# The second expert table's rows gathered as two half rows, the second half 64 partitions away

## The chip, the cores and the metric

The kernel runs on the eight cores of one Trainium2 chip. Each core does the whole block for its own 32 of the 256 tokens, without talking to the others. The time of a run is the device time of the slowest core in microseconds (us); the result is the median of several runs. A profile shows one execution, and below it is read on the slowest core, core 2, unless another is named.

## What is computed

The block is one transformer-like layer: an input normalization, a pooling branch and a differential attention branch, a projection, a normalization, and then the part that this change touches, a retrieval of single-neuron experts from two tables of 16,384 rows of 2,048 floats (8 KB):

```python
ids = jnp.take_along_axis(cidx, pos, axis=-1)     # 8 heads x 16 experts for each token
gates = jax.nn.softmax(vals, axis=-1)
...
    ug = jnp.take(u_tab, ib, axis=0)              # rows of the first table
    vg = jnp.take(v_tab, ib, axis=0)              # rows of the second table
    h = jnp.einsum('td,tkd->tk', xb, ug)
    a = (jax.nn.gelu(h.astype(jnp.float32), approximate=False) * gb).astype(xb.dtype)
    return jnp.einsum('tk,tkd->td', a, vg)
```

The output is `layer_norm(ALPHA * x + f + e)`, where `f` is this sum over experts and `e` a gated embedding. Everything is float32.

## The kernel before

The kernel is written by hand, engine by engine: each engine has its own program, and semaphores order them. Nothing is scheduled by a planner, so the order of the code is the order on each engine.

All weights and all table rows pass through one ring of 15 slots in SBUF (`RING`, 128 partitions x 8 KB a slot). `STREAM` lists the units in order: 131 dense weight tiles of 1 MB, then 32 row tiles `("u", j)` of the first table and 32 row tiles `("vexp", j)` of the second. GpSimd (POOL) starts all of these but the first three transfers. Before each, `wait_slot` makes it wait until the unit 15 places earlier has been used. A row tile is one indirect DMA, a gather: partition p of the slot receives the row whose number stands in partition p of one column of an index table.

A core has 32 tokens x 8 heads x 16 experts = 4,096 (token, expert) pairs, 128 partitions x 32 tiles. An expert that several pairs name is fetched once only: a pair that is not the first to name its expert gets a row number past the end of the table, and the gather skips it (`bounds_check`). For the second table, `VIDS` holds these numbers; TensorE has moved each row number to the partition 64 away (lines 840 to 843), so that a whole row lies in the slot half opposite to where the same pair's row of the first table lay.

The end of the program runs like this. VectorE (DVE) multiplies each row tile of the first table with the tokens (line 1331), with a second, smaller product between two of them (line 1321). When all 32 tiles are done, the hidden values go through the gelu on ScalarE (ACT), and DVE folds them into `WHICH` (line 1361). TensorE (PE) then turns `WHICH` into the weights by 128 small matmuls (line 881), 4 for each token, whose stationary operand takes the four strips of 32 partitions in the order `n ^ 2`: the weights are moved by 64 partitions, as the rows are. ACT copies one half of the tokens out of PSUM into `SEL`, DVE the other (line 1365). Then `quad` (line 537) multiplies each row tile of the second table by `SEL`: four matmuls, one for each 512 columns, each into its own strip of 32 partitions. After the last tile come the final normalization (lines 1177 to 1192) and the store.

The gathers of the first table start at line 510, those of the second at line 520.

Of the kernel before, what the change touches and what calls it, by code (L numbers as in the profile page):

```python
# [171 lines left out]
def hybrid_block_kernel(nc, a, out):  # L172
    with ExitStack() as ctx:
# [67 lines left out]
        SLOT = sb("own_slot", [P, TILES])  # L241
        VIDS = sb("second_table_rows", [P, TILES], U32)
        UIDS = sb("first_table_rows", [P, TILES], U32)
# [34 lines left out]
        PXT = XT.rearrange("p k (h q) -> p k h q", h=2)  # L278
        SEL = part(XT[:, :, :], "p k s -> p (k s)", 0, TILES, T)
        WHICH = part(XT[:, :, :], "p k s -> p (k s)", TILES * T, T, TILES)  # L280

# [130 lines left out]
        vrows_ready = sem("vrows_ready")  # L412
        vrows_swapped = sem("vrows_swapped")
        earlier_mm = sem("earlier_mm")
        lent_ready = sem("lent_ready")
# [20 lines left out]
        def slot_of(unit):  # L436
            return AT[unit] % SLOTS
# [10 lines left out]
        def wait_unit(eng, unit):  # L448

            s = slot_of(unit)  # L450
            if unit[0] in ("u", "vexp"):
                first = next(n for n in range(DENSE, len(STREAM)) if n % SLOTS == s)
                eng.wait_ge(expert_in[s], 16 * ((AT[unit] - first) // SLOTS + 1))
            else:
                loads = AT[unit] // SLOTS + 1 - (s < FIRST_TILES)
                if loads:
                    eng.wait_ge(raw_in[s], 16 * loads)
                else:
                    eng.wait_ge(first_in[s], 16)
# [14 lines left out]
        def _(pool):  # L474
# [40 lines left out]

            pool.wait_ge(rows_ready, 1)
            for j in range(TILES):
                n = AT["vexp", j]
                wait_slot(pool, n)
                pool.indirect_dma_start(  # L520
                    RING[:, n % SLOTS, :], None, a["peer_v"],
                    bass.IndirectOffsetOnAxis(ap=VIDS[:, j:j + 1], axis=0),
                    bounds_check=EXPERTS - 1, oob_is_err=False,
                ).then_inc(expert_in[n % SLOTS], 16)


        @block.tensor
        def _(pe):
# [348 lines left out]
            for t in range(T):  # L877
                if t % TOPK == 0:
                    pe.wait_ge(which_ready, t // TOPK + 1)
                for n in range(NQ):  # L880
                    r = mm(PS[n * T:(n + 1) * T, SEL_BANKS[t // TOPK], (t % TOPK) * TILES:(t % TOPK + 1) * TILES],
                           SPREADS[t // TOPK][:, t % TOPK, (n ^ 2) * T:((n ^ 2) + 1) * T], WHICH[:, t, :],
                           start=True, stop=True, skip_group_check=True)
# [4 lines left out]
            for j in range(TILES):  # L888
                quad(("vexp", j), SEL[:, j, :], EXPERT_BANK, False, j == TILES - 1)
            ln_stats(1)  # L890
# [3 lines left out]
        def _(act):  # L894
# [116 lines left out]
            for n in range(2):  # L1011
# [7 lines left out]
            copy(SEL[:, :, 0:TOPK].rearrange("p j t -> p t j"),  # L1019
                 PS[:, SEL_BANKS[0], :].rearrange("p (t j) -> p t j", t=TOPK)).then_inc(sel_act, 1)  # L1020
            nc.scalar.preload_act_table(ACT.Sqrt)
            std_of(4)
# [3 lines left out]
        def _(dve):  # L1026
# [258 lines left out]
            dve.wait_ge(vrows_swapped, 1)  # L1285
            v.tensor_copy(VIDS[:, :], PS[:, OWNER_BANK, SWAP_ROWS:SWAP_ROWS + TILES]).then_inc(rows_ready, 1)
            dve.wait_ge(earlier_mm, 1)
# [71 lines left out]
            for n in range(2):  # L1359
# [5 lines left out]
            v.tensor_copy(SEL[:, :, TOPK:T].rearrange("p j t -> p t j"),  # L1365
                          PS[:, SEL_BANKS[1], :].rearrange("p (t j) -> p t j", t=TOPK)).then_inc(sel_dve, 1)
            dve.wait_ge(unit_done, USED["vexp", TILES - 1])
            layer_norm(1, PS[:, EXPERT_BANK, :], LN_OUT, out_ready)
# [59 lines left out]
```

## Time and profile before

| | us |
|---|---|
| median of 3 runs | 610.91 (609.92 to 611.45) |
| the profiled execution | 611.75 |
| its span on the slowest core (core 2) | 609.9 |
| spans of the other cores | 604.3 to 608.4 |
| TensorE busy (matmuls), of the span | 421.8 (69%) |
| VectorE busy | 183.8 (30%) |
| GpSimd busy | 170.6 (28%) |
| moved by DMA | 199.99 MB, mean 328 GB/s |

The span runs from the first to the last instruction on a core. The time of the execution is the slowest core's span and the 1.85 us around it. A busy share says how long an engine worked, not whether anything waited for it. The DMA share of a stretch is how long, on average, the core's 16 DMA engines were moving packets.

### The profile page before, as it was taken

What the parts mean: (1) busy time and instruction counts of PE and PEld (TensorE: products, weight loads), DVE (VectorE), ACT (ScalarE), POOL (GpSimd) and SP (SyncE); (2) the same over time, 40 slices, a digit from 0 to 9 for tenths busy, and PEclk for the clock granted to TensorE, in tenths of its full rate; (3) what the DMA queues carried; (4) which work ended last, traced back from release to release, by engine and by line L of the source; (5) the groups of instructions that cost most, each with busy time, mean ns of one, the idle gap of its engine ahead of it and who ended that gap; (6) DMA issues with size and microseconds to landing.
All of it is one profiled execution on the core that took longest, in us unless ns stands there. A gap on an engine that the chain in (4) does not pass through costs nothing.

```text
span 609.9 us, 6796 instructions; the slowest of 8 cores (604.3 to 609.9 us)
## 1 busy us (share of the span) xinstructions
PE 421.8 (69%) x2912; PEld 150.0 (25%) x2912; DVE 183.8 (30%) x358; ACT 60.6 (10%) x128; POOL 170.6 (28%) x201
## 2 busy tenths in 40 slices
PE   0399999998668965656666566687555666365665
PEld 0333367675413351011002002121300101220001
DVE  2510000000021310000002004757999999600002
ACT  0202010000212202100002001550200000100000
POOL 4021111212111121112111111320587789335100
PEclk9997989999967985557556556595567666578667
DMA  8999999999999999999999999999999999999991
GB/s 238 339 332 344 342 332 348 336 338 343 335 333 348 336 344 339 325 342 342 342 341 340 329 340 331 342 334 347 333 318 336 342 343 340 333 326 339 343 316 67
DMA packets 29645, 199.99 MB, mean 328 GB/s; under 512 B 4924, under 2 KB 5196, under 8 KB 5328
## 3 DMA queue, kind: packets, MB, share of 16 engines
q0 software_dynamic: 27648, 193.71, 93.7%
q1 hardware_dynamic: 864, 5.51, 2.9%
q10 hardware_dynamic: 1104, 0.35, 0.3%
q8 instruction: 23, 0.38, 0.2%
q14 instruction: 6, 0.05, 0.0%
HBM read 206.92 MB, written 0.26 MB: 340 GB/s over the span
## 4 chain that ended last, share of the span: by engine, by line
DMA 50%; PE 29%; issue 11%; DVE 7%; ACT 1%; POOL 1%; ACTq 1%; DVEq 0%; POOLq 0%
DMA ring<-in_peer_v,second_table_rows 12%; PE ps L537 7%; DMA ring<-in_battn 7%; DMA ring<-in_pleg 7%; DMA ring<-in_gate 7%; DMA ring<-in_wout 6%; DMA ring<-in_wq 6%; PE ps L618 6%; DMA ln_in_cols<-in_ln_in 4%; PE ps L591 3%; DVE x_rows L1331 3%; PE ps L716 3%; PE ps L594 2%; PE ps L551 1%; PE ps L635 1%
## 5 line engine op out<-in xcount | busy, mean ns | idle before, releaser
L537 PE MATMUL ps<-ring,x_t 128*32 128x512 f32 x480 | 91.2, 871 | 47.4 <-DVE bias L1321 26.2
L1331 DVE SCALAR_TENSOR_TENSOR x_rows<-ring,x_rows 128x2048 f32<-128x2048 f32 x32 | 73.2, 2288 | 0.7
L537 PE MATMUL ps<-ring,probs 128*32 128x512 f32 x256 | 50.2, 882 | 29.3 <-DMA ring<-in_pleg 14.4
L520 POOL DMA_INDIRECT ring<-in_peer_v,second_table_rows x32 | 50.0, 1562 | 34.0 <-PE ps L537 20.1
L618 PE MATMUL ps<-x_t,ring 128*128 128x256 f32 x256 | 57.3, 382 | 2.9 <-DMA ring<-in_k 2.9
L510 POOL DMA_INDIRECT ring<-in_peer_u,first_table_rows x24 | 42.9, 1789 | 35.3 <-DVE first_table_rows L1299 24.2
L618 PEld LDWEIGHTS ps<-x_t,ring 128*128 128x128 f32 x256 | 48.0, 190 | 15.1 <-DMA ring<-in_k 4.8
L537 PE MATMUL ps<-ring,own_t 128*32 128x512 f32 x256 | 39.3, 713 | 8.9 <-DMA ring<-in_gate 8.9
L537 PEld LDWEIGHTS ps<-ring,x_t 128*32 128x32 f32 x480 | 13.6, 133 | 122.7 <-DVE bias L1321 61.6
L537 PE MATMUL ps<-ring,k_t 128*32 128x512 f32 x128 | 27.9, 973 | 15.9 <-DMA ring<-in_wout 15.9
L1177 DVE BATCH_NORM_STATS2 bn<-ps 128x6 f32<-128x512 f32 x2 | 1.4, 698 | 110.9 <-PE ps L537 110.9
L483 POOL DMA_DIRECT2D ring<-in_gate x32 | 16.9, 527 | 57.8 <-PE ps L618 22.7
L591 PE MATMUL ps<-ring,x_t 128*32 128x512 f32 x128 | 25.3, 656 | 0.0
L565 PE MATMUL ps<-identity,x_rows 128*128 128x128 f32 x32 | 7.3, 423 | 24.5 <-DVE x_rows L1060 21.7
L537 PEld LDWEIGHTS ps<-ring,probs 128*32 128x32 f32 x256 | 6.6, 132 | 68.6 <-DMA ring<-in_wq 32.5
L537 PE MATMUL ps<-ring,ya_t 128*32 128x512 f32 x64 | 15.5, 1061 | 9.4 <-DMA ring<-in_battn 9.4
L483 POOL DMA_DIRECT2D ring<-in_wout x16 | 8.4, 527 | 46.2 <-PE ps L537 38.9
L483 POOL DMA_DIRECT2D ring<-in_wq x16 | 8.4, 527 | 42.4 <-PE ps L537 42.4
L1106 DVE COPY k_t<-ps 128x512 f32<-128x512 f32 x2 | 1.3, 684 | 62.4 <-PE ps L618 62.4
L1321 DVE SCALAR_TENSOR_TENSOR bias<-ps,x 128x512 f32<-128x512 f32 x28 | 19.2, 687 | 0.4
L483 POOL DMA_DIRECT2D ring<-in_pleg x16 | 8.4, 528 | 37.8 <-PE ps L537 33.5
L594 PE MATMUL ps<-ring,x_t 128*32 128x512 f32 x64 | 17.4, 625 | 0.0
(255 smaller groups left out, 400.3 us busy)
## 6 DMA issues: line engine op xcount, KB each, us to landing
ring<-in_gate POOLq DMA_DIRECT2D x32, 1024.0 KB, 38.8
ring<-in_wout POOLq DMA_DIRECT2D x16, 1024.0 KB, 44.2
ring<-in_wq POOLq DMA_DIRECT2D x16, 1024.0 KB, 44.2
ring<-in_pleg POOLq DMA_DIRECT2D x16, 1024.0 KB, 44.1
ring<-in_poolq POOLq DMA_DIRECT2D x13, 1024.0 KB, 35.7
ring<-in_k POOLq DMA_DIRECT2D x8, 1024.0 KB, 30.6
ring<-in_bpool POOLq DMA_DIRECT2D x8, 1024.0 KB, 30.7
ring<-in_v POOLq DMA_DIRECT2D x8, 1024.0 KB, 44.9
```

Source lines behind the costliest of these rows:

```text
L483: pool.dma_start(RING[:, n % SLOTS, :], source(*STREAM[n])).then_inc(raw_in[n % SLOTS], 16)
L510: pool.indirect_dma_start(RING[:, n % SLOTS, :], None, a["peer_u"], bass.IndirectOffsetOnAxis(ap=rows, axis=0), bounds_check=EXPERTS - 1, ...
L520: pool.indirect_dma_start(RING[:, n % SLOTS, :], None, a["peer_v"], bass.IndirectOffsetOnAxis(ap=VIDS[:, j:j + 1], axis=0), bounds_check=E ...
L537: r = mm(PS[n * T:(n + 1) * T, bank, :], stationary, RING[:, s, n * QW:(n + 1) * QW], start=start, stop=stop, skip_group_check=True)
L551: r = mm(PS[hm * T:(hm + 1) * T, BIAS_BANK, hh * S:(hh + 1) * S], TT[:, NQ * hh + hm, LEAD - NQ * g:LEAD - NQ * g + T], OHC[:, :, LEAD - N ...
L565: r = turn(PS[:, g % 4, (k % 2) * S + tt * P:(k % 2) * S + (tt + 1) * P], X[:, tt, k * P:(k + 1) * P], IDENT)
L591: mm(PS[strip * T:(strip + 1) * T, POOL_BANK, :], XT[:, k, tokens], w[:, n * QW:(n + 1) * QW], start=first, stop=last, skip_group_check=True)
L594: r = mm(PS[n * T:(n + 1) * T, Q_BANK, :], XT[:, k, OWN], w[:, (2 + n) * QW:(3 + n) * QW], start=first, stop=last, skip_group_check=True)
L618: r = mm(PS[:, K_BANKS + h // 2, (h % 2) * S:(h % 2 + 1) * S], RING[:, slot_of(unit), c:c + VD], XT[:, k, :], start=(k == 0 and h % 2 == 0 ...
L716: r = mm(PS[:, PX_BANKS + n % 2, :], PTA[:, hh, kt, :], X[:, kt, c * QW:(c + 1) * QW], start=(kt == 0), stop=(kt == NT - 1))
L1321: v.scalar_tensor_tensor(out=BIAS[:, :, :].rearrange("p h k -> p (h k)"), in0=PS[:, LENT_BANKS[k % 2], :], scalar=1.0, in1=X1[:, :], op0=A ...
L1331: v.scalar_tensor_tensor(out=PRODUCT, in0=RING[:, slot_of(unit), :], scalar=1.0, in1=XREP, op0=ALU.mult, op1=ALU.mult, accum_out=H[:, j:j ...
```

## The change

Each row tile of the second table is now fetched by two gathers. The table is seen as 32,768 half rows of 4 KB. The first gather writes the first 1,024 columns of the slot; its row numbers are twice the row number of the pair in the same partition. The second gather writes the other 1,024 columns; its row numbers are twice the row number of the pair 64 partitions away, plus one. Skipped pairs stay skipped in both. GpSimd waits for the slot once, ahead of the first of the two, and both count on the slot's semaphore.

The weights follow the rows. The first 1,024 columns need the weights in their own partitions, the others need them moved by 64. So TensorE makes the weights unmoved, with 64 matmuls of 64 rows in place of 128 of 32, ACT and DVE copy them into `SEL` as before, and then copy them once more, the two partition halves crossed, into `CROSSED`. Ahead of the first row tile, TensorE also waits for these copies. Two of the four matmuls of a tile use `SEL`, two use `CROSSED`.

```diff
-        VIDS = sb("second_table_rows", [P, TILES], U32)
+        VIDS = [sb(f"second_table_rows{half}", [P, TILES], U32) for half in range(2)]
...
+        CROSSED = part(XT[:, :, :], "p k s -> p (k s)", 2 * TILES * T, TILES, T)
...
                 wait_slot(pool, n)
-                pool.indirect_dma_start(
-                    RING[:, n % SLOTS, :], None, a["peer_v"],
-                    bass.IndirectOffsetOnAxis(ap=VIDS[:, j:j + 1], axis=0),
-                    bounds_check=EXPERTS - 1, oob_is_err=False,
-                ).then_inc(expert_in[n % SLOTS], 16)
+                for half in range(2):
+                    columns = slice(half * D // 2, (half + 1) * D // 2)
+                    pool.indirect_dma_start(
+                        RING[:, n % SLOTS, columns], None, a["peer_v"].rearrange("e (h c) -> (e h) c", h=2),
+                        bass.IndirectOffsetOnAxis(ap=VIDS[half][:, j:j + 1], axis=0),
+                        bounds_check=2 * EXPERTS - 1, oob_is_err=False,
+                    ).then_inc(expert_in[n % SLOTS], 16)
...
             for j in range(TILES):
-                quad(("vexp", j), SEL[:, j, :], EXPERT_BANK, False, j == TILES - 1)
+                unit = ("vexp", j)
+                wait_unit(pe, unit)
+                if j == 0:
+                    pe.wait_ge(crossed_act, 1)
+                    pe.wait_ge(crossed_dve, 1)
+                for n in range(NQ):
+                    weights = SEL if n < 2 else CROSSED
+                    r = mm(PS[n * T:(n + 1) * T, EXPERT_BANK, :], weights[:, j, :],
+                           RING[:, slot_of(unit), n * QW:(n + 1) * QW], start=False, stop=(j == TILES - 1),
+                           skip_group_check=True)
+                r.then_inc(unit_done, 1)
...
-            v.tensor_copy(VIDS[:, :], PS[:, OWNER_BANK, SWAP_ROWS:SWAP_ROWS + TILES]).then_inc(rows_ready, 1)
+            v.tensor_scalar(VIDS[0][:, :], ROWF, 2.0, None, ALU.mult).then_inc(rows_ready, 1)
+            v.tensor_scalar(VIDS[1][:, :], PS[:, OWNER_BANK, SWAP_ROWS:SWAP_ROWS + TILES], 2.0, 1.0,
+                            ALU.mult, ALU.add).then_inc(rows_ready, 1)
```

On GpSimd, at the end of its program, the last gathers of the first table are followed by those of the second. Before:

```order
L510 DMA ring<-in_peer_u,first_table_rows 128x2048 [waits unit_done,dots_done] x17
L520 DMA ring<-in_peer_v,second_table_rows 128x2048 [waits unit_done,dots_done,rows_ready]
L520 DMA ring<-in_peer_v,second_table_rows 128x2048 [waits unit_done,dots_done] x10
L520 DMA ring<-in_peer_v,second_table_rows 128x2048 [waits dots_done] x4
L520 DMA ring<-in_peer_v,second_table_rows 128x2048 [waits unit_done] x17
```

Now, with the two index tables told apart:

```order
L514 DMA ring<-in_peer_u,first_table_rows 128x2048 [waits unit_done,dots_done] x17
L526 DMA ring<-in_peer_v,second_table_rows0 128x1024 [waits unit_done,dots_done,rows_ready]
L526 DMA ring<-in_peer_v,second_table_rows1 128x1024
L526 DMA ring<-in_peer_v,second_table_rows0 128x1024 [waits unit_done,dots_done]
L526 DMA ring<-in_peer_v,second_table_rows1 128x1024
```

The 32 gathers have become 64; of each pair only the first waits.

On TensorE, between the last product with the first table (`hidden`) and the first row tile of the second. Before (`x_t` is the tensor that holds `WHICH` and `SEL`; `spare` and `k_t` hold the spread matrices):

```order
L819 MATMUL ps<-identity,hidden 32x32 x3
L881 MATMUL ps<-x_t,spare 32x32 [waits which_ready]
L881 MATMUL ps<-x_t,spare 32x32 x63
L881 MATMUL ps<-x_t,k_t 32x32 [waits which_ready]
L881 MATMUL ps<-x_t,k_t 32x32 x63
L537 MATMUL ps<-ring,x_t 32x512 [waits expert_in13,sel_dve,sel_act]
L537 MATMUL ps<-ring,x_t 32x512 x3
```

Now:

```order
L825 MATMUL ps<-identity,hidden 32x32 x3
L888 MATMUL ps<-x_t,spare 64x32 [waits which_ready]
L888 MATMUL ps<-x_t,spare 64x32 x31
L888 MATMUL ps<-x_t,k_t 64x32 [waits which_ready]
L888 MATMUL ps<-x_t,k_t 64x32 x31
L903 MATMUL ps<-ring,x_t 32x512 [waits crossed_act,expert_in13,crossed_dve,sel_dve,sel_act]
L903 MATMUL ps<-ring,x_t 32x512 x3
```

Half of the small matmuls are gone, and the first row tile waits for two more copies. On ACT and on DVE each, two copies of 64 partitions stand behind the one into `SEL`; they are the same on both engines, so DVE's rows stand for both. Before:

```order
L1361 TENSOR_TENSOR x_t<-x_t,expert_weight_t 128x512 [waits dve_self]
L1361 TENSOR_TENSOR x_t<-x_t,expert_weight_t 128x512
L1365 COPY x_t<-ps 128x16x32 [waits sel_mm]
L1177 BN_STATS bn<-ps 128x6 [waits unit_done]
L1178 BN_AGGR mean_var<-bn 128x2 [waits dve_self]
```

Now:

```order
L1385 TENSOR_TENSOR x_t<-x_t,expert_weight_t 128x512 [waits dve_self]
L1385 TENSOR_TENSOR x_t<-x_t,expert_weight_t 128x512
L1389 COPY x_t<-ps 128x16x32 [waits sel_mm]
L1392 COPY x_t<-ps 64x16x32 x2
L1199 BN_STATS bn<-ps 128x6 [waits unit_done]
```

The new pair of copies is the last work of DVE before the final normalization.

## Rows read from the trace of the kernel before

**Rows 1.** Spans and granted TensorE clocks, three of the eight cores.

```profile
core 2: 609.9 us, clock 0.740
...
core 4: 608.4 us, clock 0.743
core 5: 604.3 us, clock 0.746
```

**Rows 2.** Core 2 in stretches: length, busy PE to POOL, clock, DMA share, GB/s.

```profile
530.00:560.00 30.00, 18.11 (x356) 6.62 (x344) 1.14 (x2) 2.40 (x2) 12.16 (x13) 0.84 0.99 326
560.00:580.00 20.00, 13.26 (x64) 1.66 (x64) 0.00 (x0) 0.00 (x0) 4.65 (x5) 0.59 1.00 343
580.00:590.00 10.00, 5.61 (x32) 0.76 (x32) 0.00 (x0) 0.00 (x0) 0.00 (x0) 0.67 0.99 338
590.00:602.00 12.00, 10.22 (x52) 1.37 (x48) 0.00 (x0) 0.00 (x0) 0.00 (x0) 0.57 0.44 167
598.00:600.00 2.00, 2.00 (x16) 0.34 (x8) 0.00 (x0) 0.00 (x0) 0.00 (x0) 0.50 0.16 66
```

**Rows 3.** TensorE from the weights to the last row tile: start, us, what, [idle before].

```profile
529.58 1.93 PE L881 MATMUL ps<-x_t,spare 128*32 128x32 f32 x128 [1.82 <-DVE x_t L1361]
...
537.77 0.65 PE L881 MATMUL ps<-x_t,k_t 128*32 128x32 f32 x29 [5.12 <-issue]
539.58 10.15 PE L537 MATMUL ps<-ring,x_t 128*32 128x512 f32 x80 [1.16 <-issue]
...
553.05 1.07 PE L537 MATMUL ps<-ring,x_t 128*32 128x512 f32 x8 [1.48 <-DMA ring<-in_peer_v,second_table_rows]
...
597.27 5.41 PE L537 MATMUL ps<-ring,x_t 128*32 128x512 f32 x32 [0.23 <-DMA ring<-in_peer_v,second_table_rows]
```

**Rows 4.** GpSimd: gathers of the second table in order of time.

```profile
486.51 2.08 POOL L520 DMA_INDIRECT ring<-in_peer_v,second_table_rows  x1 [0.73 <-issue]
488.90 2.52 POOL L520 DMA_INDIRECT ring<-in_peer_v,second_table_rows  x1 [0.30 <-issue]
491.72 2.52 POOL L520 DMA_INDIRECT ring<-in_peer_v,second_table_rows  x1 [0.30 <-issue]
...
528.54 0.99 POOL L520 DMA_INDIRECT ring<-in_peer_v,second_table_rows  x1 [0.30 <-issue]
542.33 0.99 POOL L520 DMA_INDIRECT ring<-in_peer_v,second_table_rows  x1 [12.80 <-PE ps L537]
...
557.12 0.99 POOL L520 DMA_INDIRECT ring<-in_peer_v,second_table_rows  x1 [0.30 <-issue]
...
568.76 0.99 POOL L520 DMA_INDIRECT ring<-in_peer_v,second_table_rows  x1 [1.42 <-PE ps L537]
```

**Rows 5.** VectorE: two products beside those gathers, the last product, the copy.

```profile
491.09 2.29 DVE L1331 SCALAR_TENSOR_TENSOR x_rows<-ring,x_rows 128x2048 f32<-128x2048 f32 x1
...
493.31 0.69 DVE L1321 SCALAR_TENSOR_TENSOR bias<-ps,x 128x512 f32<-128x512 f32 x1
...
525.08 2.29 DVE L1331 SCALAR_TENSOR_TENSOR x_rows<-ring,x_rows 128x2048 f32<-128x2048 f32 x1
...
538.46 1.01 DVE L1365 COPY x_t<-ps 128x512 f32<-128x512 f32 x1 [8.34 <-PE ps L881]
```

**Rows 6.** ScalarE: its copy into `SEL`.

```profile
531.59 1.12 ACT L908 ACTIVATE x_t<-ps 128x512 f32<-128x512 f32 x1 [3.01 <-PE ps L881]
```

**Rows 7.** VectorE: the index copy, ns min/median/max, first and last start.

```profile
L1286 DVE CAST second_table_rows<-ps x1: 184/184/184, 423.9 to 423.9; 128x32 uint32<-128x32 f32 x1
```

**Rows 8.** DMA queues (packets, MB, share of 16 engines) and issues (us to landing).

```profile
q0 software_dynamic: 27648, 193.71, 93.7%
...
q10 hardware_dynamic: 1104, 0.35, 0.3%
...
ring<-in_peer_v,second_table_rows POOLq DMA_INDIRECT x32, 31.8
...
out<-probs_t SPq DMA_DIRECT2D x1, 256.0 KB, 2.0
```

More of the change, by code:

```diff
@@ L413, in hybrid_block_kernel @@
         vrows_swapped = sem("vrows_swapped")
+        crossed_act = sem("crossed_act")
+        crossed_dve = sem("crossed_dve")
         earlier_mm = sem("earlier_mm")
@@ L451, in wait_unit @@
             if unit[0] in ("u", "vexp"):
-                first = next(n for n in range(DENSE, len(STREAM)) if n % SLOTS == s)
-                eng.wait_ge(expert_in[s], 16 * ((AT[unit] - first) // SLOTS + 1))
+                gathers = sum(2 if STREAM[n][0] == "vexp" else 1
+                              for n in range(DENSE, AT[unit] + 1) if n % SLOTS == s)
+                eng.wait_ge(expert_in[s], 16 * gathers)
             else:
@@ L514, in _ @@
                 ).then_inc(expert_in[n % SLOTS], 16)
-            pool.wait_ge(rows_ready, 1)
+            pool.wait_ge(rows_ready, 2)
             for j in range(TILES):
@@ L879, in _ @@
                     pe.wait_ge(which_ready, t // TOPK + 1)
-                for n in range(NQ):
-                    r = mm(PS[n * T:(n + 1) * T, SEL_BANKS[t // TOPK], (t % TOPK) * TILES:(t % TOPK + 1) * TILES],
-                           SPREADS[t // TOPK][:, t % TOPK, (n ^ 2) * T:((n ^ 2) + 1) * T], WHICH[:, t, :],
+                for n in range(2):
+                    half = slice(n * HALF, (n + 1) * HALF)
+                    r = mm(PS[half, SEL_BANKS[t // TOPK], (t % TOPK) * TILES:(t % TOPK + 1) * TILES],
+                           SPREADS[t // TOPK][:, t % TOPK, half], WHICH[:, t, :],
                            start=True, stop=True, skip_group_check=True)
@@ L1020, in _ @@
                  PS[:, SEL_BANKS[0], :].rearrange("p (t j) -> p t j", t=TOPK)).then_inc(sel_act, 1)
+            for half in range(2):
+                r = copy(CROSSED[half * HALF:(half + 1) * HALF, :, 0:TOPK].rearrange("p j t -> p t j"),
+                         PS[(1 - half) * HALF:(2 - half) * HALF, SEL_BANKS[0], :]
+                         .rearrange("p (t j) -> p t j", t=TOPK))
+            r.then_inc(crossed_act, 1)
             nc.scalar.preload_act_table(ACT.Sqrt)
@@ L1366, in _ @@
                           PS[:, SEL_BANKS[1], :].rearrange("p (t j) -> p t j", t=TOPK)).then_inc(sel_dve, 1)
+            for half in range(2):
+                r = v.tensor_copy(CROSSED[half * HALF:(half + 1) * HALF, :, TOPK:T].rearrange("p j t -> p t j"),
+                                  PS[(1 - half) * HALF:(2 - half) * HALF, SEL_BANKS[1], :]
+                                  .rearrange("p (t j) -> p t j", t=TOPK))
+            r.then_inc(crossed_dve, 1)
             dve.wait_ge(unit_done, USED["vexp", TILES - 1])
```

## The prediction

> **What bounds the kernel now.** I read the stretches of the end first. From 530 to 590 us the 16 DMA engines are busy 99 to 100% of the time at 326 to 343 GB/s, while no other engine is busy throughout [rows 2]. So what ends the kernel is the moving of bytes, and the change moves the same bytes. Next I read where this stops. From 590 to 602 us the share falls to 0.44, and from 598 to 600 only 0.16 of the engines still move [rows 2]: some have emptied their queues while a few still carry their part of the last tiles. TensorE shows who waits: from 553.05 each tile's matmuls start on a DMA, and the last four tiles run from 597.27 to 602.68 [rows 3]. The rest of the span, 602.7 to 609.9, is the final normalization and the store, which the change leaves alone. Last I read the cores: the slowest takes 609.9 us, the fastest 604.3 [rows 1]. The time is the slowest core's, so the last engine of that core decides.
>
> A property of these engines matters below. With all of them busy, one gets 343 / 16 = 21.4 GB/s; from 598 to 600 us one busy engine gets 66 / (0.16 x 16) = 25.8 [rows 2]. So a shared limit, not the engine, sets the rate while all are busy, and an engine has about 20% to spare.
>
> **The index tables.** Two small DVE operations stand for one of 184 ns [rows 7]. That delays the chain behind them by some 0.2 us, which the queued transfers hide: a gather of the second table lands 31.8 us after its issue [rows 8]. Nothing.
>
> **Twice the gathers on GpSimd.** A gather takes 0.99 us with 0.30 between two where nothing hinders it, as at 557.12. Beside DVE's products it takes 2.52, and one gather follows another every 2.82 us [rows 4]: the one of 491.72 starts inside the 2.29 us product of 491.09 and ends at 494.24, with the short product of 493.31, so one gather gets through for each pair of products [rows 4, 5]. Work through the 64 gathers. From 486.5 to 517 there are 12 in place of 12 tiles, so six tiles. From there to the end of the products at 527.4, I count six more between the shorter pieces. The other 46 follow at 1.29 us each from 528.6, and the last ends at about 528.6 + 46 x 1.29 - 0.3 = 587.6, where it was 569.8. Tile 28 (counted from 0) is issued by about 580, and its matmuls before start at 597.27. The last bytes need some 3.5 us after the last issue: 2.0 from issue to landing, taken from the store of 256 KB [rows 8], and 1.5 for half a megabyte at 343 GB/s. That is 591.1 against a last landing near 601.6. So 10.5 us of cover remain, and **the term is 0**. GpSimd's idle 12.80 us [rows 4] is what pays for it. The engines that are ahead may run dry for a moment; they are the ones that idle after 590 anyway, and the others then get more of the shared rate. If the cover went, each 0.1 us more on a gather would cost 4.6 us.
>
> **The new waits on TensorE.** The weights take 529.58 to 538.42, of which 5.12 us is a gap that the profile puts down to nothing [rows 3]. The other 3.7 us are halved, about -1.9. Behind them two copies of 64 partitions each are added on DVE, at most 1.01 us each [rows 5], and two on ACT, at most 1.12 each [rows 6], which run while DVE still waits. So the first row tile starts between 2 us earlier and 2 us later than 539.58. Queued behind that wait are all 128 matmuls of the table; GpSimd waits for them from tile 15 on. Tile 15 is now gather 31, at about 528.6 + 12 x 1.29 = 544, where tile 0 is done by 541; and the first ten tiles run in 10.15 us, after which TensorE waits for DMA [rows 3]. **The term is 0**; without that cover it would be -2 to +2.
>
> **More packets.** 27,648 packets of the queue are exactly 192 transfers x (128 rows + 16 completions) [rows 8]; 32 more transfers add 4,608. What a packet costs apart from its bytes comes from two queues. One of q10 takes 0.003 x 16 x 609.9 us / 1,104 = 26.5 ns for 317 bytes, one of q0 0.937 x 16 x 609.9 us / 27,648 = 331 ns for 7,006 [rows 8]. The straight line through both leaves 12 ns. 4,608 x 12 ns / 16 = 3.5 us is the upper end. The lower end is 0, because an engine has 20% to spare while all are busy; fewer bytes are not moved, so no gain. I stand near the lower end: the cost shows where engines run alone, the last 12 us of the 84 that 28.7 MB take at 340 GB/s (3,508 rows of the second table on core 2, counted from the inputs by the kernel's rule). 3.5 x 12 / 84 = **+0.5 us**.
>
> **Who carries what.** A gather skips the pairs whose expert another pair has fetched, so partitions carry unequal numbers of rows. A pair of partitions 64 apart carries the same bytes before and after; only its division changes, from all of the partner's rows to half of one's own and half of the partner's. Neither direction is favoured by that, so **the term is 0**, and the bounds are wide. Below: what core 2 moves after 590 us, 167 GB/s x 12 us = 2.0 MB, would take 5.9 us if all engines shared it at 338 GB/s [rows 2], so perfect division ends the transfers at 595.9, -5.7. Above: the cores are eight such divisions, and they lie 5.6 us apart [rows 1]; the slowest of eight new ones may lie half of that higher, +2.8. The Trainium skill, "DMA: Bandwidth & Descriptors", section "The descriptor swizzle", says which partitions an engine writes: 8 x (partition >> 6) + ((partition >> 2) & 7). By that and the inputs, core 2's most loaded engine goes from 470 rows of both tables to 466.5, and core 5's from 460 to 468.5; at 0.32 to 0.38 us a row (8 KB at 25.8 or 21.4 GB/s) core 2 gains 1.1 to 1.3 us, core 5 loses about 3 and still ends below it, and the sum would be 1.2 us lower. No row of this trace names the engines.
>
> **The sum.** 611.75 for the profiled execution (609.9 and 1.85 around it) + 0.5 = 612.25. The median lies 0.84 below that execution: 611.4.
>
> **Rivals.**
> 1. *GpSimd becomes the bound (slower).* It decides from 1.29 + 10.5 / 46 = 1.52 us from gather to gather. At 1.6 the time grows by 46 x 0.08 = 3.7 us: 615.1. For it: beside DVE a gather has taken 2.52 [rows 4]. Against: DVE does next to nothing from 539.5 to 602 [rows 2, 5].
> 2. *Packets cost in full (slower).* +3.5 in place of +0.5: 614.4. It holds if the shared limit counts packets, not bytes. Against: an engine alone is 20% quicker.
> 3. *The division happens to favour the last engines (faster).* Half of the bound, -2.9 + 0.5: 608.5.
> 4. *It happens to go against them (slower).* +2.8 + 0.5: 614.2.
> 5. *Every transfer pays in line.* If each of the 32 added ones held up the stream by the 2.0 us of the store [rows 8], 64 us: 675. Against: tiles follow each other with a DMA share of 1.00 [rows 2]. The same skill page, section "Anatomy of one DMA", gives about 2.0 us of fixed cost to each transfer and its rules ask for 1 MB or more in each, which speaks against halves; the trace has that cost hidden behind queued work.
> 6. *Skipping fails.* If the second table's skipped pairs (4,096 - 3,508 = 588 on core 2) were fetched, 4.8 MB at 340 GB/s: +14, 625.
>
> **Chances.** Forecast 0.47, rival 1 0.10, 2 0.13, 3 0.20, 4 0.07, 5 0.01, 6 0.02. About 0.3%, 1.8 us, is what a measurement of this kernel can tell from no change. Faster by more: 0.20 (rival 3). Within: 0.47. Slower by more: 0.33. The range leaves out rivals 5 and 6, half of rival 1 and the ends of 3 and of the packet bound: 607.5 to 615.5.
>
> **What would show it.** The gathers of the second table should number 64, end near 588, and cost 0.99 us from 529 on. The DMA share should stay near 1.00 to 588, and the rate near 340 GB/s. After 590 the share should fall in much the same way, with the last tile's matmuls ending at 601 to 604 on the slowest core. Wrong would be: gathers at a steady pace of 1.5 us or more, each tile's matmuls waiting right behind its gather (rival 1); a lower rate from 510 on (rival 2); a last tile some microseconds earlier or later at an equal rate (rivals 3 and 4).

## Result, and the profile after

| | before | after |
|---|---|---|
| median of 6 runs, us | 611.23 (609.92 to 612.11) | 625.57 (622.92 to 626.82) |
| ratio, 95% interval | | 1.0226 (1.0209 to 1.0243) |
| the profiled execution, us | 611.75 | 625.83 |

The change makes the kernel 2.3% slower, 14.3 us. The prediction was 611.4 us with a range up to 615.5, next to no change (+0.5).

The spans by core come first, where [rows 1] has them of before:

```profile
core 2: 614.7 us, clock 0.751
core 7: 624.0 us, clock 0.745
die 0 (median of its cores): 612.4 us, clock 0.742
die 1 (median of its cores): 616.4 us, clock 0.756
```

The loss is not the same everywhere. Core 2, the slowest before, takes 4.8 us more than its 609.9; core 7 is now at 624.0. Its die has the slightly higher clock, so the clock is not what makes it slow. What TensorE does shows the difference. Its timeline on core 7, from the weights on (start, us, engine and line, operation, count, idle time before and its releaser):

```profile
530.19 3.67 PE L888 MATMUL ps<-x_t,spare 128*64 128x32 f32 x64 [1.82 <-DVE x_t L1385]
...
534.92 0.46 PE L888 MATMUL ps<-x_t,k_t 128*64 128x32 f32 x5 [0.99 <-issue]
...
541.61 0.43 PE L888 MATMUL ps<-x_t,k_t 128*64 128x32 f32 x3 [1.77 <-issue]
...
548.22 2.13 PE L888 MATMUL ps<-x_t,k_t 128*64 128x32 f32 x34 [0.52 <-issue]
553.61 11.35 PE L903 MATMUL ps<-ring,x_t 128*32 128x512 f32 x79 [3.26 <-DVE x_t L1392]
...
600.26 1.01 PE L903 MATMUL ps<-ring,x_t 128*32 128x512 f32 x1 [1.90 <-issue]
...
606.82 9.95 PE L903 MATMUL ps<-ring,x_t 128*32 128x512 f32 x77 [0.45 <-issue]
```

The same view of core 2:

```profile
531.04 3.61 PE L888 MATMUL ps<-x_t,k_t 128*64 128x32 f32 x64
537.93 11.71 PE L903 MATMUL ps<-ring,x_t 128*32 128x512 f32 x80 [3.27 <-DVE x_t L1392]
```

On core 2 the 128 passes (a matmul is two) run back to back. They take 7.04 us, from 527.61 to 534.65. From their start to the first row tile are 10.32 us, where [rows 3] has 10.00. On core 7 the first 64 passes run as fast, and then TensorE drips: one to five passes, a gap put down to `issue`, which means that the profile shows nothing TensorE waits for, and so on for 15 us. "To drip" below means this pattern. The first row tile starts at 553.61. All four cores of that die drip (the gaps in this stage sum to 8.5 to 10.5 us) and none of the other four (0.0). GpSimd on core 7:

```profile
491.62 2.55 POOL L526 DMA_INDIRECT ring<-in_peer_v,second_table_rows  x1 [0.27 <-issue]
...
544.48 0.99 POOL L526 DMA_INDIRECT ring<-in_peer_v,second_table_rows  x1 [0.27 <-issue]
556.36 0.99 POOL L526 DMA_INDIRECT ring<-in_peer_v,second_table_rows  x1 [10.89 <-PE ps L903]
...
577.58 0.99 POOL L526 DMA_INDIRECT ring<-in_peer_v,second_table_rows  x1 [3.85 <-remote]
...
601.52 0.99 POOL L526 DMA_INDIRECT ring<-in_peer_v,second_table_rows  x1 [0.27 <-issue]
```

Three things are to be seen. Gathers are issued without a pause until 545.47, beside the weights; before, GpSimd stood idle there [rows 4]. TensorE stops dripping at 548, soon after GpSimd has stopped. And the gather of tile 15, which needs tile 0 done, waits 10.89 us; the 34 gathers left take until 602.5. The stretches, core 7 and then core 2 (columns as in [rows 2]):

```profile
530.00:560.00 30.00, 16.05 (x168) 10.30 (x172) 3.77 (x5) 4.40 (x4) 15.19 (x16) 0.53 0.79 264
560.00:580.00 20.00, 15.69 (x82) 4.17 (x78) 0.00 (x0) 0.00 (x0) 12.88 (x13) 0.91 0.96 301
580.00:590.00 10.00, 7.93 (x54) 2.78 (x47) 0.00 (x0) 0.00 (x0) 7.93 (x8) 1.00 0.89 294
590.00:602.00 12.00, 6.41 (x9) 0.88 (x9) 0.00 (x0) 0.00 (x0) 9.38 (x10) 0.73 0.98 309
```

```profile
530.00:560.00 30.00, 21.26 (x192) 8.23 (x190) 3.04 (x3) 4.39 (x4) 22.99 (x24) 0.67 1.00 322
560.00:580.00 20.00, 12.31 (x52) 1.42 (x56) 0.00 (x0) 0.00 (x0) 15.12 (x17) 0.50 1.00 331
580.00:590.00 10.00, 7.26 (x40) 0.76 (x32) 0.00 (x0) 0.00 (x0) 5.72 (x6) 0.67 1.00 325
590.00:602.00 12.00, 8.51 (x44) 0.96 (x40) 0.00 (x0) 0.00 (x0) 0.00 (x0) 0.65 0.50 195
```

On core 7 the DMA engines stand empty for (1 - 0.79) x 30 + (1 - 0.96) x 20 + (1 - 0.89) x 10 = 8.2 us, and a backlog of 77 passes follows at 606.82. On core 2 the share is 1.00 as before, but the rate is 331 GB/s where [rows 2] has 343.

The drip does not end with the weights. It comes back in the row tiles, from 565 and from 586, each time some 9 us after GpSimd has taken up its gathers again. These gaps sum to 9.0 to 14.6 us on cores 4 to 7, and to 0.0 on the others. So on core 7 TensorE is the last to finish, and not the transfers:

```profile
604.00:606.00 2.00, 1.55 (x2) 0.12 (x1) 0.00 (x0) 0.00 (x0) 0.00 (x0) 0.50 0.58 223
606.00:608.00 2.00, 1.55 (x9) 0.66 (x12) 0.00 (x0) 0.00 (x0) 0.00 (x0) 0.50 0.02 6
```

Its last rows have landed at 606.6, and its last row matmul ends at 616.77, 10.2 us later. On core 2 before, these were 601.3 and 602.68, 1.4 us apart.

### The profile page after: what moved, and what is told of

Read it like the earlier page. It is cut to its first block, busy times and chain, and to the rows that moved or that the text cites. A ratio compares the mean times of both kernels' runs of the same rounds, so it can differ in the third digit from the quotient of the medians.

```text
span 624.0 us, 6610 instructions; the slowest of 8 cores (607.1 to 624.0 us)
## 1 busy us (share of the span) xinstructions
PE 428.4 (69%) x2784; PEld 156.9 (25%) x2784; DVE 185.9 (30%) x361; ACT 62.1 (10%) x130; POOL 204.1 (33%) x233
## 3 DMA queue, kind: packets, MB, share of 16 engines
q0 software_dynamic: 32256, 193.25, 91.7%
## 4 chain that ended last, share of the span: by engine, by line
DMA 39%; PE 36%; issue 14%; DVE 9%; ACT 1%; SPq 0%; DVEq 0%
PE ps L903 8%; DMA ring<-in_battn 7%; DMA ring<-in_gate 7%; DMA ring<-in_pleg 7%; DMA ring<-in_wout 7%; DMA ring<-in_wq 6%; PE ps L543 6%; PE ps L624 6%; DMA ring<-in_poolq 5%; DVE x_rows L1355 3%; PE ps L722 3%; PE ps L597 3%; PE ps L600 2%; PE ps L888 2%; PE ps L557 1%
## 5 line engine op out<-in xcount | busy, mean ns | idle before, releaser
L526 POOL DMA_INDIRECT ring<-in_peer_v,second_table_rows x64 | 84.9, 1326 | 31.9 <-issue 16.1
L543 PE MATMUL ps<-ring,x_t 128*32 128x512 f32 x224 | 47.5, 958 | 26.2 <-DVE bias L1345 24.5
L903 PE MATMUL ps<-ring,x_t 128*32 128x512 f32 x256 | 49.4, 676 | 17.0 <-issue 13.2
L543 PE MATMUL ps<-ring,k_t 128*32 128x512 f32 x128 | 28.1, 976 | 16.9 <-DMA ring<-in_wout 16.9
L487 POOL DMA_DIRECT2D ring<-in_gate x32 | 16.9, 527 | 63.8 <-PE ps L624 24.4
L597 PE MATMUL ps<-ring,x_t 128*32 128x512 f32 x128 | 23.9, 655 | 5.0 <-DMA ring<-in_poolq 5.0
L903 PEld LDWEIGHTS ps<-ring,x_t 128*32 128x32 f32 x256 | 13.5, 121 | 52.1 <-issue 51.9
L543 PEld LDWEIGHTS ps<-ring,x_t 128*32 128x32 f32 x224 | 6.3, 139 | 65.8 <-DVE bias L1345 60.0
L571 PE MATMUL ps<-identity,x_rows 128*128 128x128 f32 x32 | 5.6, 349 | 22.2 <-DVE x_rows L1082 21.9
```

The lines of the kernel that those rows point to most:

```text
L487: pool.dma_start(RING[:, n % SLOTS, :], source(*STREAM[n])).then_inc(raw_in[n % SLOTS], 16)
L526: pool.indirect_dma_start(RING[:, n % SLOTS, columns], None, a["peer_v"].rearrange("e (h c) -> (e h) c", h=2), bass.IndirectOffsetOnAxis(a ...
L543: r = mm(PS[n * T:(n + 1) * T, bank, :], stationary, RING[:, s, n * QW:(n + 1) * QW], start=start, stop=stop, skip_group_check=True)
L597: mm(PS[strip * T:(strip + 1) * T, POOL_BANK, :], XT[:, k, tokens], w[:, n * QW:(n + 1) * QW], start=first, stop=last, skip_group_check=True)
L903: r = mm(PS[n * T:(n + 1) * T, EXPERT_BANK, :], weights[:, j, :], RING[:, slot_of(unit), n * QW:(n + 1) * QW], start=False, stop=(j == TIL ...
```

## Experiments

The experiments ran on four chips, where the kernel before took 619.91, 613.26, 619.36 and 611.93 us, so only ratios to the kernel before on the same chip are compared. "Gaps" are the idle times of TensorE between weight matmuls, summed from the timeline of a core; gaps in the row tiles are named as such. The die that drips differs from chip to chip (cores 4 to 7 above and on the third chip, cores 0 to 3 on the others), but was the same one in all runs of a chip.

### Which part of the change (first chip)

**E1, half rows with the old weights.** Both halves of a row go to the swapped partition; no crossed copies. Against the change:

```diff
-            v.tensor_scalar(VIDS[0][:, :], ROWF, 2.0, None, ALU.mult).then_inc(rows_ready, 1)
+            v.tensor_scalar(VIDS[0][:, :], PS[:, OWNER_BANK, SWAP_ROWS:SWAP_ROWS + TILES], 2.0, None,
+                            ALU.mult).then_inc(rows_ready, 1)
...
-                    weights = SEL if n < 2 else CROSSED
+                quad(("vexp", j), SEL[:, j, :], EXPERT_BANK, False, j == TILES - 1)
```

> The 64 half-row gathers alone: both halves of a row go to the partition 64 away, so the weights are made and used as in the kernel before, without crossed copies. Theory G (the doubled gathers and packets cost the 14 us: GpSimd's issue and the late first weights hang on them): 619 to 627 us, weights again with gaps on some cores. Theory W (the new way of making the weights costs them): 611 to 615 us.

Measured: 1.0171 (1.0081 to 1.0261), gaps of 11.1 to 16.6 us on cores 0 to 3, 2.9 to 4.5 on the others.

**E2, whole rows with the new weights.** 32 gathers of 8 KB rows; all four matmuls of a tile use `CROSSED`.

```diff
+def whole(j):
+    return True
...
-                    weights = SEL if n < 2 else CROSSED
+                    weights = SEL if n < 2 and not whole(j) else CROSSED
```

> The new weights alone: 32 gathers of whole rows, moved by 64 partitions as before, but the weights are made by 64 matmuls of 64 rows and copied twice, and all four matmuls of a tile use the crossed copy. Theory G: 610 to 613 us, first tile's matmuls near 540 us. Theory W: 618 to 626 us, with TensorE's gaps in the weights and GpSimd waiting some 10 us for the first tile.

Measured: 1.0001 (0.9976 to 1.0027); no gap on any core. TensorE on core 1:

```profile
535.63 3.63 PE L900 MATMUL ps<-x_t,spare 128*64 128x32 f32 x64 [1.82 <-DVE x_t L1398]
539.06 3.61 PE L900 MATMUL ps<-x_t,k_t 128*64 128x32 f32 x64
545.94 4.50 PE L915 MATMUL ps<-ring,x_t 128*32 128x512 f32 x20 [3.27 <-DVE x_t L1405]
```

So the new weights, the crossed copies and the added waits cost nothing that can be measured; the loss comes with the half-row gathers. Even the single gap that core 2 shows before, 5.12 us [rows 3], and the other cores too (4.4 to 5.5 us), is gone, without any gain. That gap is no drip. One packet of 16 KB of the queue `q8 instruction` falls into it, here on core 2 before, from 535 to 537 us:

```profile
q8 instruction: 1, 0.02, 3.6%
```

On each of the eight cores such a packet lands 1.1 to 1.6 us before TensorE goes on at the end of this gap, so it looks like a wait for instructions; no run tests it. The drip is not tied to such packets: in the changed kernel's weights it goes on for 2.5 us on core 4 after one has landed at 543.03, and on core 5 it ends 2 us before one starts at 544.24.

**E3 and E4, halves for one half of the tiles only.** In E3 tiles 0 to 15 are fetched as whole rows and 16 to 31 as halves; in E4 the other way round.

```diff
+def whole(j):
+    return j < TOPK      # E3;  j >= TOPK in E4
```

> Tiles 0 to 15 as whole rows, 16 to 31 as two halves, weights as in the change. If the loss comes from half rows that move and are issued while TensorE makes the weights (529 to 550 us), this takes most of it away: 611 to 616 us, GpSimd's last gather near 586. If it comes from the packets at any time, half of it stays: 616 to 620.

> Tiles 0 to 15 as two halves, 16 to 31 as whole rows, weights as in the change. If the half rows beside the weights start TensorE late, the wait of some 10 us on GpSimd stays on the same cores, but the 17 gathers behind it need only 22 us and it is made up for: 612 to 617 us. If GpSimd's issue were no part of the loss: 618 or more.

Measured: E3 1.0048 (1.0014 to 1.0083), no gap in the weights; E4 1.0063 (1.0035 to 1.0092), gaps of 8.6 to 10.8 us on cores 0 to 3. GpSimd at tile 15, E3 on core 7 and E4 on core 0, then TensorE's row tiles in E3 on core 1:

```profile
528.37 0.99 POOL L530 DMA_INDIRECT ring<-in_peer_v,second_table_whole_rows  x1 [0.27 <-issue]
542.51 0.99 POOL L530 DMA_INDIRECT ring<-in_peer_v,second_table_whole_rows  x1 [13.16 <-PE ps L915]
```

```profile
545.04 0.99 POOL L538 DMA_INDIRECT ring<-in_peer_v,second_table_rows  x1 [0.30 <-issue]
555.54 0.99 POOL L538 DMA_INDIRECT ring<-in_peer_v,second_table_rows  x1 [9.51 <-PE ps L915]
```

```profile
561.56 0.59 PE L915 MATMUL ps<-ring,x_t 128*32 128x512 f32 x1 [0.85 <-issue]
...
598.73 8.81 PE L915 MATMUL ps<-ring,x_t 128*32 128x512 f32 x79 [0.15 <-issue]
```

In E3 the first 15 tiles are issued by 529.4 on core 7, ahead of the weights, and the weights don't drip. In E4 they last until 546 on core 0, and the weights do. But in E3 the row tiles drip on cores 0 to 3, beside the half rows of tiles 16 to 31: the gaps sum to 8.6 to 12.7 us, to 0.0 on the others. On core 1 that lasts until 598.73, soon after its last gather at 597.3. Each alone costs 3 to 4 us, both together, in E1, 10.6 (5.0 to 16.2).

### What the late start costs

**E5, the change again (second chip).**

> The changed kernel itself once more, beside the other variants on one chip, so that their ratios can be set against its own. Two theories are now open. Theory L (late weights, then GpSimd's pace): the half rows that flow while TensorE makes the weights go along with a late start of the second table on the cores of one die; GpSimd waits there some 10 us ahead of tile 15, and the 34 gathers behind that wait, at 1.27 us each, cannot make it up. Rival theory P (packets): the 4,096 additional row packets of a core cost some 14 us at the end on their own, and the late start is a side effect that costs nothing. Both expect the ratio of the first result, 1.022 (1.015 to 1.027). L expects the cores with the late start to be 5 us or more longer than the others, with their last gather at 596 us or later against 581 to 588.

Measured: 1.0231 (1.0187 to 1.0276). Against the kernel before on that chip, the spans of cores 4 to 7, which don't drip, are 2.9 us longer on average over the runs, those of cores 0 to 3 11.6 us, cores 1 and 3 16 us. Both theories expected such a ratio.

**E6, all half rows, but weights that cannot drip.**

```diff
-                    r = mm(PS[half, SEL_BANKS[t // TOPK], (t % TOPK) * TILES:(t % TOPK + 1) * TILES],
-                           SPREADS[t // TOPK][:, t % TOPK, half], WHICH[:, t, :],
+                    if t % TOPK == TOPK - 1:
+                        r = mm(PS[half, SEL_BANKS[t // TOPK], 0:TOPK * TILES],
+                               SPREADS[t // TOPK][:, t % TOPK, half], WHICH[:, t + 1 - TOPK:t + 1, :],
```

> All 64 half-row gathers as in the change, but the weights come from 4 matmuls of 512 columns in place of 64 of 32: each bank is filled by its last token's spread matrix, so the weights of all but two tokens are wrong (left out); the copies, the crossed copies and the 128 matmuls of the row tiles stay. With 4 instructions the stage cannot drip over 10 us. Theory L: the first row tile starts near 536 to 541 us on all cores, GpSimd waits under 2 us ahead of tile 15, the last gather ends at 581 to 589, and the ratio to the kernel before falls to 1.007 (1.003 to 1.011), which is what the packets cost by themselves. Rival P: the ratio stays at 1.018 to 1.025, because the same packets flow.

Measured: 1.0069 (1.0041 to 1.0096). The gathers and their bytes are those of E5 on the same chip, so theory P falls: of 14 us, 10 go when the late weights go. TensorE on core 1:

```profile
531.82 1.92 PE L889 MATMUL ps<-x_t,k_t 128*64 128x512 f32 x4
537.01 7.66 PE L904 MATMUL ps<-ring,x_t 128*32 128x512 f32 x48 [3.27 <-DVE x_t L1393]
545.10 0.59 PE L904 MATMUL ps<-ring,x_t 128*32 128x512 f32 x1 [0.44 <-issue]
```

The drip is not gone, it has moved into the row tiles, from 545 on, where the gaps of cores 0 to 3 sum to 16.9 to 19.5 us. These cores are 4.6 us longer than before on average, where E5 has 11.6, and the others 3.4. So a drip costs less where the row tiles have started in time. That the ratio meets the 1.007 of theory L is in part luck: L had no drip left in it, and core 1, 7.1 us longer, drips.

**E8 and E12, whole rows and late weights.** Each weight matmul is issued several times: four times (E8, second chip), then three times for the first half of the tokens and twice for the second (E12, third chip).

```diff
+                    for again in range(4):      # E12: range(3 if t < TOPK else 2)
                         r = mm(PS[half, SEL_BANKS[t // TOPK], (t % TOPK) * TILES:(t % TOPK + 1) * TILES],
```

> Whole rows in 32 gathers, new weights with crossed copies as in the second experiment, and each of the 64 weight matmuls is issued four times (same result), which delays the first row tile of the second table by some 3 x 3.67 = 11 us on every core, as the late start of the changed kernel does. Theory L: the delay alone costs nothing, because the queue holds some 30 us of rows and GpSimd has only 17 gathers of 1.27 us behind its wait: GpSimd waits about 10 us more ahead of tile 15, the last gather ends near 577 to 582, the ratio is 0.998 to 1.004. A rival, that a late start costs its 10 us whatever follows: ratio 1.012 to 1.018.

> The run with the weights issued four times put the first row tile 22 us late, not 11, since a weight matmul is two passes of 57 ns each and 64 x 2 x 57 ns = 7.3 us is one round. Here the first half of the tokens is issued three times and the second half twice, so the first row tile comes 11 us late on every core, with whole rows in 32 gathers. Theory L (a late start costs only with 34 gathers behind it): ratio 0.998 to 1.004. Rival D (a late start of 11 us is never made up in full, since the 22 us cost 15): ratio 1.006 to 1.016.

Measured: E8 1.0266 (1.0242 to 1.0290), E12 1.0034 (1.0007 to 1.0062). E8 was mis-sized: a weight matmul is two passes, and the first tile came 22 us late. In E12 GpSimd waits 20.55 us on core 0 and 19.7 to 23.2 on the eight cores, where 13.1 to 13.2 is usual with whole rows (E2) and 12.80 was before [rows 4]:

```profile
554.82 0.99 POOL L530 DMA_INDIRECT ring<-in_peer_v,second_table_whole_rows  x1 [20.55 <-PE ps L916]
```

So with 17 gathers behind the wait and full queues ahead of it, some 7 to 10 us of delay cost 2.1 us, and 22 us cost 16. A late start is made up in part, and only if it is short. No run has a late start with 34 gathers behind it and no drip in the row tiles. So how much of the 10 us is GpSimd's pace behind its wait, and how much TensorE's backlog at the end, is not shown.

### What makes TensorE drip

**E7, empty second gathers (second chip).** Whole rows; behind each gather a second one that skips all 128 rows.

```diff
+                    pool.indirect_dma_start(
+                        NOWHERE[:, j, :], None, a["peer_v"].rearrange("e (h c) -> (e h) c", c=4),
+                        bass.IndirectOffsetOnAxis(ap=VIDS[0][:, j:j + 1], axis=0),
+                        bounds_check=512 * EXPERTS - 1, oob_is_err=False,
```

> Whole 8 KB rows of the second table, as before, with the new weights and the crossed copies (all four matmuls use the crossed set), but behind each of the 32 gathers a second gather of 128 row numbers that all lie past the table's end, so that it skips every row and writes nothing. GpSimd issues 64 gathers and the queue's packet count rises as in the change (to 32,256 or near), while no half row is moved. If the number of gathers, or GpSimd's issuing, is what makes TensorE's weights late: gaps of 8 us or more in that stage on one die's cores, a wait of about 10 us ahead of tile 15 there, and a ratio of 1.01 or more. If it takes rows moved as 4 KB packets: no gap, no such wait; landing and completion of 32 empty gathers cost at most 32 x 16 x 26 ns / 16 = 0.8 us, ratio 0.998 to 1.005.

Measured: 1.0209 (1.0175 to 1.0243). The page's queue line, and TensorE on core 1:

```profile
q0 software_dynamic: 28672, 192.91, 91.5%
```

```profile
533.42 0.44 PE L906 MATMUL ps<-x_t,k_t 128*64 128x32 f32 x4 [0.96 <-issue]
...
546.75 2.16 PE L906 MATMUL ps<-x_t,k_t 128*64 128x32 f32 x37 [1.14 <-issue]
552.16 10.22 PE L921 MATMUL ps<-ring,x_t 128*32 128x512 f32 x72 [3.26 <-DVE x_t L1411]
```

No half row moves, the queue has 1,024 packets more and not 4,608 (that count was expected wrongly), and the time is that of the change. The cores without drip are only 1.2 us longer.

**E9, gathers held back (third chip).** In the changed kernel GpSimd waits for the weights ahead of tile 9.

```diff
+                if j == 9:
+                    pool.wait_ge(sel_mm, 2)
```

> The changed kernel with one wait more: GpSimd starts the gathers of tile 9 and later only when TensorE has made both sets of weights, so no gather is issued in that stage. Two theories of the late start. Theory G (gathers issued beside it): TensorE gets its instructions late on one die's cores for as long as GpSimd issues gathers one after another; in the kernel before, GpSimd stands idle from 529.5 to 542.3. Rival Q (what is queued): the late start comes of the larger number of transfers and packets in flight. By G the drip vanishes: gaps of at most 1 us in the weights on all cores, first row tile near 536 to 541, GpSimd idle from about 529 to 537, then 46 gathers at 1.27 us, the last ending near 596, ratio 1.007 to 1.013. By Q the gaps stay at 8 us or more on one die, the gathers end past 600, ratio 1.02 or more.

Measured: 1.0165 (1.0124 to 1.0205), between the ranges of the two theories, but the drip in the weights is gone on all eight cores, as theory G said. TensorE on core 5:

```profile
539.38 3.61 PE L890 MATMUL ps<-x_t,k_t 128*64 128x32 f32 x64
546.26 10.77 PE L905 MATMUL ps<-ring,x_t 128*32 128x512 f32 x63 [3.27 <-DVE x_t L1394]
...
567.02 1.01 PE L905 MATMUL ps<-ring,x_t 128*32 128x512 f32 x1 [1.61 <-issue]
```

The drip comes later, in the row tiles, on cores 4 to 7 (9.9 us longer than before on average); cores 0 to 3 don't drip and are still 7.1 us longer. On them GpSimd lost 8 us and issues its last gather at 597 to 601. So holding the gathers back moves the drip and does not take the loss away.

**E10, 12 empty gathers in the kernel before; E11, other work of GpSimd in their place (third chip). E13, 24 plain loads; E14, empty gathers of 32 rows (fourth chip).** All stand ahead of the wait for tile 15, where GpSimd was idle.

```diff
+                if j == 15:
+                    for i in range(12):
+                        pool.indirect_dma_start(          # E14: NOWHERE[0:32, ...], EMPTY[0:32, ...]
+                            NOWHERE[:, i, :], None, a["peer_v"].rearrange("e (h c) -> (e h) c", c=4),
+                            bass.IndirectOffsetOnAxis(ap=EMPTY[:, i:i + 1], axis=0),
...
+                    for i in range(120):                  # E11
+                        nc.gpsimd.iota(NOWHERE[:, 2 * i:2 * i + 2], [[1, 2]], base=0, channel_multiplier=0,
...
+                    for i in range(24):                   # E13
+                        pool.dma_start(NOWHERE[:, i, :], a["peer_v"][i * P:(i + 1) * P, 0:4]).then_inc(empty_in, 16)
```

> The kernel before, whole rows and old weights, with one addition: ahead of the wait for tile 15 GpSimd issues 12 gathers that skip every row (12 x 1.27 = 15 us, about from 529 to 545, where it stood idle). Theory G: the weights' gaps grow from about 5 to 9 us or more on one die's cores, the first row tile starts at 545 or later there; the stream of rows itself is as before, so the ratio is 1.000 to 1.012. Rival Q: 12 empty gathers add next to nothing to what is queued, the gaps stay near 5 us and the ratio within 0.3% of 1.

> The kernel before, and in the same place as in the run with empty gathers GpSimd does 120 small number-generating instructions (2 columns each) that move nothing by DMA. If any instruction on GpSimd beside the weights made TensorE late, gaps of 9 us or more on one die's cores. If it takes gathers (theory G): gaps near 5 us or less as before, ratio 0.997 to 1.004, as long as the 120 end by about 545.

> The kernel before, and in the place where the 12 empty gathers stood GpSimd starts 24 plain loads of 128 x 4 numbers (24 x 0.53 us = 13 us) in their own small tile. If any transfer that GpSimd issues beside the weights makes TensorE late: gaps of 9 us or more in the weights on one die's cores, ratio 1.003 to 1.012. If it takes gathers, whose addresses come from a table: gaps near 5 us as before, ratio 0.998 to 1.005.

> As the run with 12 empty gathers in the kernel before, but each has 32 row numbers in place of 128. If TensorE is held back by what is written for each row, the gaps shrink with the rows, to 7 us or less where 128 rows gave 12 to 18, ratio 0.998 to 1.005. If each gather counts as such, gaps of 9 us or more on one die and a ratio of 1.004 to 1.012, as long as 12 of them still take some 15 us.

| | ratio (95%) | gaps, dripping die | gaps, other die |
|---|---|---|---|
| E10 12 empty gathers | 1.0075 (1.0035 to 1.0115) | 11.7 to 18.4 us | 4.2 to 5.0 us |
| E11 120 small instructions | 1.0020 (0.9998 to 1.0042) | none drips | 4.6 to 5.7 us |
| E13 24 plain loads | 1.0055 (1.0030 to 1.0080) | none drips | 4.1 to 5.2 us |
| E14 12 empty gathers of 32 rows | 1.0065 (1.0044 to 1.0086) | 11.6 to 17.7 us | 4.1 to 4.9 us |

The sums hold the single gap of the kernel before too. E10 on core 4, GpSimd and TensorE; then TensorE in E13 on core 2:

```profile
551.37 1.00 POOL L524 DMA_INDIRECT nowhere<-in_peer_v,no_rows  x1 [0.30 <-issue]
560.38 1.00 POOL L530 DMA_INDIRECT ring<-in_peer_v,second_table_rows  x1 [8.02 <-PE ps L548]
```

```profile
542.72 0.34 PE L892 MATMUL ps<-x_t,spare 128*32 128x32 f32 x5 [1.09 <-issue]
...
554.20 0.53 PE L892 MATMUL ps<-x_t,spare 128*32 128x32 f32 x20 [1.19 <-issue]
...
557.64 2.79 PE L548 MATMUL ps<-ring,x_t 128*32 128x512 f32 x12 [1.15 <-issue]
```

```profile
531.23 1.57 PE L887 MATMUL ps<-x_t,k_t 128*32 128x32 f32 x99
537.53 0.65 PE L887 MATMUL ps<-x_t,k_t 128*32 128x32 f32 x29 [4.72 <-issue]
```

Twelve gathers that move nothing, put beside the weights of the kernel before, make the drip; on core 4 it ends 2 us after the last of them. The small instructions of E11, 9.8 us of them, and plain loads don't make it, and a gather of 32 rows makes it as one of 128 does. So it is the gather as such that TensorE pays for while gathers follow one another, on one die. The 0.55% of E13 has another cause, which was not looked into.

## Why the prediction was wrong

**The step that failed: "The new waits on TensorE", "The term is 0".** It took the weights' pace from a trace in which GpSimd stands idle all the while, the 12.80 us of [rows 4], and the prediction itself filled that idle time with gathers. It put tile 0's end at 541 and the gather of tile 15 at 544. The gather was ready at 545.47, close to that; tile 0 began at 553.61, and the wait was 10.89 us. E7 and E10 show that the gathers do it, E6 and E5 what it costs: 1.0069 without the late weights, 1.0231 with them. The step also took it that behind the first ten tiles TensorE waits for DMA. On core 7 it drips there too and ends 10.2 us after the last rows. And "halved" was wrong: half as many passes took 7.04 us where the others took 3.7, at a granted clock of 0.50 in the first half of the stage in both (1.2 GHz). E2 shows that this cost nothing.

**"Twice the gathers on GpSimd", 0.** The pace and the counts of the working held: 2.82 us from gather to gather beside DVE, then 1.26 to 1.29, and on core 2, without drip, the last gather ends at 587.2 where 587.6 was worked out. The 10.5 us of cover were there too, but they were spent by the wait of the other step: on core 7 the last gather ends at 602.5. The two terms were each set to 0 on the same idle time. Rival 1 came true in part: the cover went and the late gathers held up the transfers, but at an unchanged pace, where it had looked for a slower gather, from 1.52 us on; and what ended last on core 7 was TensorE.

**"More packets", +0.5.** Mis-sized. On the cores that don't drip the change costs 2.9 us on average (E5; 1.4 to 6.0 us in the single executions of the first pair), near the upper end of the bounds of 0 to 3.5, rival 2. The count of [rows 8] plus 4,608 is the 32,256 measured:

```profile
q0 software_dynamic: 32256, 193.25, 91.7%
```

The sign of rival 2 is in the rate. On the second chip cores 4 to 7 move 323 to 325 GB/s from 510 to 590 with half rows (E5), and 331 to 334 with whole rows and empty gathers (E7). That is 2.7%, and of 84 us an estimate of 2.3. So the 20% that one engine has to spare did not help: the rate that they share is lower with half rows. In E7 the same cores are 1.2 us longer than before, so up to 1.2 of the 2.9 us may belong to 32 more transfers, even empty ones.

**"Who carries what", 0.** Not settled. The four cores without drip in E5 lie 2.2 to 3.5 us above the kernel before, core 5 at 3.4, which is no sign of the 3 us that the estimate by engines had it lose on top, and nothing got faster, so rival 3 falls. But on core 2 of the first pair a few engines end late, the last rows landing at 605.8 where it was 601.3; after, and then before:

```profile
602.00:604.00 2.00, 1.07 (x8) 0.16 (x8) 0.00 (x0) 0.00 (x0) 0.00 (x0) 1.00 0.13 51
```

```profile
600.00:602.00 2.00, 1.96 (x20) 0.43 (x16) 0.00 (x0) 0.00 (x0) 0.00 (x0) 0.90 0.05 20
```

No run parts the lower rate from the new division, so rival 4 may hold a share of the 2.9 us.

**Rivals 5 and 6** fall. The Trainium skill, "DMA: Bandwidth & Descriptors", section "Anatomy of one DMA", gives each transfer about 2.0 us of fixed cost. E7's 32 added transfers cost 1.2 us together where nothing drips, so this cost does not add up here. Had skipping failed, q0 of core 2 would carry 4.8 MB more; it carries 193.71 MB as before [rows 8].

**The index tables**, 0, held: on core 7 the second table's first gather starts at 486.44, where core 2 had 486.51 before [rows 4].

Not settled is why gathers reach TensorE, and why on one die only. The cores that drip also lack landing records of gathers in the trace (462 to 522 of 1,536 on cores 4 to 7 after, 9 at most on the others). The same die lacks some in kernels that don't drip (29 to 90 of 1,024 in E2, E8, E11, E12 and E13, 3 at most on the other), and more where more gathers follow one another (103 to 160 of 1,216 in E10 and E14, about a third in the change). So the recording of the profile may have a part in the drip, and it is not shown that the drip, or the 14.3 us, would be there without it. The Trainium skill, "NOTIFIC — the notification-queue block", section 7.1, says that back-pressure inside that block can throttle an engine. No run here shows it, since every run was recorded. In the profile before, cores 0 to 3 are the ones that lack records (35 to 71 of 1,024), so it is likely from another chip than the profile after, and differences of single cores between the two are rough.

## What to carry to other kernels

A duration read from a trace holds only beside the work that ran there: before an engine's idle time is filled, look at what runs on the other engines in it. Where two terms are both set to nothing by the same idle time, price them together. In these profiles, gathers issued one after another slow the matmuls beside them, small ones and those of 512 columns, on one die. Issued ahead of such a stage they leave it alone (E3); held back behind it, they slowed the next (E9). Half as many large gathers were better than twice as many small ones: E2 has a ratio of 1.0001, the change 1.0226.

## What the runs showed of the hardware

While GpSimd issues gathers back to back, TensorE on one die's cores gets mostly one to six fp32 passes at a time, 0.7 to 2.2 us apart, after a first 64 passes of 64 rows (50 of 32 rows) at full pace; the gaps in the weights sum to 8 to 18 us here. In the row tiles it does the same after 79 passes of 512 columns (core 7). It takes the gathers, empty or not (12 suffice), not the bytes, plain loads (E13) or 120 small instructions of GpSimd (E11). An empty gather occupies GpSimd for 1.00 us with 128 rows and for 0.92 with 32, so its price is mostly in the gather, not in the rows. With all DMA engines busy a core moved 323 to 325 GB/s in half rows of 4 KB and 331 to 334 in whole rows (E5, E7).
